# A decoder block on eight cores: the last group of the first MLP pass in halves, x and out pieces in turn, value stores in parts

## The diff under test

Four groups of edits:

- In the last group of MLP pass 0 the second matmuls now run all 16 output blocks of tile 0 and then all 16 of tile 1. The squares, sums and root of the final norm of tile 0, and 11 of its 16 final products, run while tile 1 is in work. The last w_ff2 piece of that group has the fourth ring slot, which is free once the second attention stage is over. The banks of the output projection and of the roots are permuted; the first group of projection 1 no longer waits for all of projection 0's additions.
- On SyncE the w_out pieces of the second projection, the stores of tile 0 and the loads of x tile 3 are asked for in turn, and mTg of tile 3 is loaded among them instead of in pass 0.
- The values of the last x tile are stored in three parts, each as soon as its heads are out of PSUM, instead of in one store after the last.
- Small constants and the k weights are asked for one step later at the start. In both attention stages queries and gate rows are asked for ahead of keys and values; stage 1 starts 6 steps into pass 0 instead of 4, and its second key/value chunk is asked for after the first two MLP groups. The first w_ff pieces of each pass are asked for two additions earlier.

```diff
...
     def halves_in_turn(p, fg):
-        return p == NP - 1 and fg == NFG - 1
+        return fg == NFG - 1
 
...
             return done + 4 * (r + 1)
-        return done + 16 + (48 if halves_in_turn(p, fg) else 8 * (r - 3))
+        if fg == NFG - 1:
+            return done + 16 + (48 if p == NP - 1 else 16 + 4 * (r - 3))
+        return done + 16 + 8 * (r - 3)
 
...
     for piece in range(N_PIECES):
+        if piece == PIECES - 1:
+            slot_of.append(3)
+            before_in_slot.append(-1)
+            loads_through.append(1)
+            continue
         slot = min(range(4 if piece >= PIECES + OUTS else 3), key=slot_free)
...
         early_parts.setdefault(24 + k, []).append(("z0", k))
-    M_LEAD, M_TAIL = 4, 216
+    M_LEAD, M_TAIL = 6, 216
     m_steps = [[] for _ in range(M_LEAD)] + spread(first[4] - first[2], M_TAIL - 1 - M_LEAD) + [[] for _ in range(32 * NFG - M_TAIL + 1)]
...
     def op_banks(tt):
-        return (1, 3, 4) if tt == 0 else (0, 1, 5, 7)
+        return (1, 3, 4) if tt == 0 else (0, 5, 7, 1)
 
...
 
-    FINAL_ROOT = {2: 2, 3: 3, 6: 0, 7: 1, 8: 5}
+    FINAL_ROOT = {2: 1, 3: 2, 6: 0, 7: 1, 8: 5}
 
...
     def sq_no(ev, k):
-        return 32 + 2 * k + ev - 2 if ev in (2, 3) else 16 * ev + k
+        return 16 * ev + k
 
     def add_no(ev, k):
-        return 30 + 2 * (k - 1) + ev - 2 if ev in (2, 3) else 15 * ev + k - 1
+        return 15 * ev + k - 1
 
...
                 load_xq(1, i)
-            for dst, src in ((par[:, 0:1], par_d[:]), (g2col[:], g2col_d[:]), (gacol[:], gacol_d[:]),
-                             (ggcol[:], ggcol_d[:]), (lngcol[:], lngcol_d[:]), (lnbcol[:], lnbcol_d[:]), (gfcol[:], gfcol_d[:]), (wsTf[:], wsT_d[:])):
-                e.dma_start(out=dst, in_=src).then_inc(s_const, 16)
 
...
                     load_xq(oi, i)
+                if oi == 2:
+                    for dst, src in ((par[:, 0:1], par_d[:]), (g2col[:], g2col_d[:]), (gacol[:], gacol_d[:]),
+                                     (ggcol[:], ggcol_d[:]), (lngcol[:], lngcol_d[:]), (lnbcol[:], lnbcol_d[:]), (gfcol[:], gfcol_d[:]), (wsTf[:], wsT_d[:])):
+                        e.dma_start(out=dst, in_=src).then_inc(s_const, 16)
 
...
                     u = unit_of(i)
+                    if n == n_of[q] - 1 and u + 2 < 16 * (st + 1):
+                        q2, h2 = (u + 2) // NH, (u + 2) % NH
+                        e.wait_ge(s_PV, i + 1)
+                        if u >= NH:
+                            load_F(q2, h2)
+                        if q2 == 1 and h2 == 4:
+                            e.wait_ge(s_kst[1], 16 * (NT + 1))
+                        if q2 >= 1 and u + 2 >= NH + 2:
+                            load_q(q2, h2)
+                    if n == n_of[q] - 1 and u in (NH - 3, NH - 2):
+                        e.wait_ge(s_PV, i + 1)
+                        e.wait_ge(s_kst[0], 16 * (NT + 1))
+                        load_q(1, u - NH + 3)
                     if n == n_of[q] - 1 or items[i + 1][4] != items[i][4]:
...
                         c += 1
-                    if n == n_of[q] - 1 and u + 2 < 16 * (st + 1):
-                        q2, h2 = (u + 2) // NH, (u + 2) % NH
-                        e.wait_ge(s_PV, i + 1)
-                        if u >= NH:
-                            load_F(q2, h2)
-                        if q2 == 1 and h2 in (0, 4):
-                            e.wait_ge(s_kst[h2 // 4], 16 * (NT + 1))
-                        if q2 >= 1:
-                            load_q(q2, h2)
                     if (q, h, n) in ((1, 2, 0), (3, 1, 1)):
...
             e.wait_ge(s_kst[1], 16 * NT)
-            e.wait_ge(s_vst, 16 * NT)
+            e.wait_ge(s_vst, 16 * (NT + 2))
             load_kv(0, 2, 0)
...
             e.wait_ge(s_mst, 16 * NCH)
+            load_q(2, 0)
+            load_F(2, 0)
             load_kv(2, 0, 0)
-            load_F(2, 0)
-            load_q(2, 0)
+            e.wait_ge(s_g, g_f1(0, 0, 1) + 1)
             load_kv(2, 0, 1)
+            load_q(2, 1)
+            load_F(2, 1)
             load_kv(2, 0, 2)
-            load_F(2, 1)
-            load_q(2, 1)
             att = attention_steps(1)
...
                     e.wait_ge(s_mta, 4 * NH)
-                    load_mTg(3)
                 if 32 * NFG - 28 <= un < 32 * NFG - 24:
...
             o2 = p_out(2, 0)
-            for piece in range(o2, o2 + 4):
-                load_out(piece)
+            load_out(o2)
             store_out(0, 0)
+            load_out(o2 + 1)
             store_out(0, 1)
-            load_out(o2 + 4)
             store_out(0, 2)
+            load_out(o2 + 2)
             store_out(0, 3)
-            load_out(o2 + 5)
-            for i in (3, 2, 1, 0):
+            load_out(o2 + 3)
+            for n, i in enumerate((3, 2, 1, 0)):
                 e.wait_ge(s_out[0][i], 16)
                 load_x(3, i)
-                if i == 2:
-                    load_out(o2 + 6)
-            for piece in range(o2 + 7, o2 + OUTS):
+                load_out(o2 + 4 + n)
+                if n == 1:
+                    load_mTg(3)
+            for piece in range(o2 + 8, o2 + OUTS):
                 load_out(piece)
...
                     e.wait_ge(s_wo[slot_of[p]], 16 * loads_through[p])
-                if i >= len(banks):
+                if i >= len(banks) or t == 3:
                     e.wait_ge(s_opa, 16 * t + i - len(banks) + 1)
-                elif t == 3:
-                    e.wait_ge(s_opa, 16 * 3)
+                if t == 1 and i == 3:
+                    e.wait_ge(s_opa, 16)
+                if t == 2 and i == 3:
+                    e.wait_ge(s_fo, 16)
                 bank = ps[banks[i % len(banks)]]
...
             e.wait_ge(s_evA, n_by["A"])
-            gmlp_done(e)
+            e.wait_ge(s_gl, NCH)
+            e.wait_ge(s_gm, N_GM)
             e.wait_ge(s_mT[1], 32)
             for k in range(16):
-                if k == 0:
-                    e.wait_ge(s_opa, 16)
                 outproj(1, k)
...
                         if k == 1:
-                            norm_sum(2)
-                        if k == 5:
                             norm_sum(3)
...
                     if halves_in_turn(p, fg):
-                        for hf, part in ((0, 0), (1, 0), (1, 1)):
+                        for hf, part in ((0, 0), (1, 0), (1, 1))[:2 + p]:
                             for k in range(16):
                                 second(k, hf, part=part)
-                                if hf == 1 and k == (4, 5)[part]:
+                                if p == 0 and hf == 1 and k == 2:
+                                    norm_sum(2)
+                                if p == 1 and hf == 1 and k == (4, 5)[part]:
                                     norm_sum(6 + part)
...
                              func=AF.Copy, scale=Rcol[:, oi, b:b + 1] if oi < NCH else 1.0).then_inc(s_evA, 1)
+
+            def store_last_v(pi):
+                e.wait_ge(s_evA, use_cnt[use_no["v", NT - 1, pi, 3]])
+                h0, heads = V_HEADS[pi]
+                tt = ORDER[NT - 1]
+                e.dma_start(out=Vs[h0:h0 + heads, :, tt % NCH, tt // NCH, :].rearrange("h p x -> p h x"),
+                            in_=vst[:, h0:h0 + heads, :, :].rearrange("p h b d -> p h (b d)")).then_inc(s_vst, 16)
 
...
                             k += 1
+                        if oi == NT - 1:
+                            store_last_v(pi)
                     if oi == 0:
...
                             x_square(1, pr)
-                    if kind != "f":
+                    if kind == "v":
                         store_v(oi)
...
                     e.wait_ge(s_rl, n_f1(ev // 4, NFG - 1, 15))
-                if ev == 2:
+                if ev == 3:
                     e.wait_ge(s_f2e, 32 * NFG)
...
                 else:
-                    norm_rsqrt(2)
+                    norm_rsqrt(3)
                     for k in range(16):
...
                         norm_square(4, k, 2)
-                        if k == 6:
-                            norm_rsqrt(3)
                     for k in range(16):
...
                             square_to_aT(p, fg, n)
-                        elif fg == NFG - 1 and not halves_in_turn(p, fg):
-                            k = n - 16
-                            if k == 0:
-                                e.wait_ge(s_mta, 4 * NH)
-                            for hf in range(2):
-                                e.wait_ge(s_f2e, n_f2(p, fg, k, hf))
-                                norm_square(ev_out(2 * p + hf), k, 2 * p + hf)
                         if p == 0 and un == M_TAIL:
...
                             attention_rsqrt(3)
+                if p == 0:
+                    e.wait_ge(s_mta, 4 * NH)
+                    for hf in range(2):
+                        for k in range(16):
+                            e.wait_ge(s_f2e, n_f2(0, NFG - 1, k, hf))
+                            norm_square(2 + hf, k, hf)
```

(44 more changed lines are left out.)

## The computation

```python
D_MODEL = 2048; BATCH = 4; SEQ = 4096; D_FF = 4 * D_MODEL   # 8 attention heads and 8 gMLP heads of 128

h = rmsnorm(x, norm_mix_g)
z = einsum('bsd,de->bse', h, w_in)                  # q, k, v, forget gates, zu, zv
attn = forgetting_attention(q, k, v, log_f)         # causal, logits + F[t] - F[s], F = cumsum(log f)
gm = chunked_spatial_gating(zu, zv, ...)            # gelu, layernorm, causal mix within chunks of 128
merged = concatenate([rmsnorm(attn), rmsnorm(gm)])
x = x + einsum('bse,ed->bsd', merged, w_out)
h2 = rmsnorm(x, norm_ffn_g)
a = relu(einsum('bsd,df->bsf', h2, w_ff1))
x = x + einsum('bsf,fd->bsd', a * a, w_ff2)
return rmsnorm(x, norm_final_g)
```

## Where the time went without the edit

| | |
|---|---|
| time, median of 3 runs | 3170.2 us (3163.65 to 3520.14) |
| the profiled execution's own time | 3179.16 us |
| its span, slowest core (core 2) | 3177.1 us (cores 3153.2 to 3177.1) |
| PE busy | 3104.8 us, 98% |
| DVE, ACT, POOL busy | 44%, 28%, 32% |
| longest wait of PE | 17.4 us, L836 for Wv<-w_v, at the start |
| chain that ended last | PE 92%, DMA 4%, DVE 2% |

### One profiled run, no edit

The page is one execution under the profiler, slowest core; times in us unless marked ns, Lnnn a source line. Parts: engine busy times, 40 slices in busy tenths (PEclk is TensorE's granted clock), DMA queues, the critical chain, the costliest instruction groups (busy, mean ns, idle before and its releaser), DMA issues.

```text
span 3177.1 us, 46939 instructions; the slowest of 8 cores (3153.2 to 3177.1 us)
## 1 busy us (share of the span) xinstructions
PE 3104.8 (98%) x15265; PEld 1484.4 (47%) x15265; DVE 1404.3 (44%) x2308; ACT 893.9 (28%) x1431; POOL 1018.4 (32%) x1046
## 2 busy tenths in 40 slices
PE   7999999999999999999999999999999999999998
PEld 4555555444444344444444444443444444444445
DVE  4313234763455365656656565435232232233225
ACT  3231303662322234343444434131101000100103
POOL 1342401680003356656555665142200000000005
PEclk9999999999999999999999999999999999999999
DMA  9677445662134555555555544645654344434443
GB/s 206 163 162 166 107 96 105 137 130 59 41 127 173 126 106 101 99 104 103 109 101 101 104 93 88 140 101 197 138 115 77 72 77 80 78 72 77 80 78 122
DMA packets 97354, 350.25 MB, mean 110 GB/s; under 512 B 9952, under 2 KB 36704, under 8 KB 67168
## 3 DMA queue, kind: packets, MB, share of 16 engines
q0 software_dynamic: 25728, 163.62, 29.9%
q1 hardware_dynamic: 51456, 163.71, 18.5%
q10 hardware_dynamic: 19936, 19.92, 1.8%
HBM read 466.73 MB, written 52.49 MB: 163 GB/s over the span
## 4 chain that ended last, share of the span: by engine, by line
PE 92%; DMA 4%; DVE 2%; issue 1%; ACT 1%; SPq 0%; POOL 0%; DVEq 0%; POOLq 0%; ACTq 0%
PE ps L1146 27%; PE ps L1165 27%; PE ps L863 13%; PE ps L816 5%; PE ps L872 3%; PE ps L942 3%; PE ps L930 3%; PE ps L1051 3%; PE ps L1053 3%; PE ps L836 1%; DMA Vs<-vst 1%; DMA Q<-QTs 1%; DMA wring<-w_ff 1%; DMA xq<-x_ext 1%; DVE X L1802 1%
## 5 line engine op out<-in xcount | busy, mean ns | idle before, releaser
L1146 PE MATMUL ps<-h2T,wring 128*128 128x512 bf16 x4096 | 929.4, 380 | 4.8 <-DMA wring<-w_ff 4.8
L1165 PE MATMUL ps<-aT,wringb 128*128 128x512 bf16 (+1 forms) x4224 | 923.9, 373 | 0.3 <-DVE X L1824 0.3
L1165 PEld LDWEIGHTS ps<-aT,wringb 128*128 128x128 bf16 x4224 | 411.9, 98 | 465.2 <-issue 3.5
L1146 PEld LDWEIGHTS ps<-h2T,wring 128*128 128x128 bf16 x4096 | 401.3, 98 | 484.0 <-issue 14.2
L1960 POOL TENSOR_TENSOR accm<-accm,Pm 128x512 f32<-128x512 f32 (+3 forms) x416 | 436.6, 1050 | 208.5 <-ACT Pm L1328 185.1
L1824 DVE TENSOR_TENSOR X<-X,ps 128x512 f32<-128x512 f32 (+1 forms) x528 | 347.2, 668 | 316.9 <-PE ps L1165 316.7
L863 PE MATMUL ps<-hT,W 128*128 128x512 bf16 x2048 | 482.7, 381 | 0.1
L1328 ACT ACTIVATE Pm<-Tm,NEGF 128x512 bf16<-128x512 f32 x448 | 302.7, 676 | 501.8 <-DVE Tm L1582 271.9
L1582 DVE SCALAR_TENSOR_TENSOR Tm<-ps,Fm 128x512 f32<-128x512 f32 x448 | 283.3, 633 | 299.4 <-PE ps L930 262.9
L1448 ACT ACTIVATE aT<-ps 128x512 bf16<-128x512 f32 x256 | 152.2, 594 | 856.9 <-DVE ps L1818 856.3
L1818 DVE SCALAR_TENSOR_TENSOR ps<-ps,R 128x512 f32<-128x512 f32 x256 | 178.8, 698 | 449.0 <-PE ps L1146 447.6
(11 more groups left out here) (173 smaller groups left out, 2186.5 us busy)
## 6 DMA issues: line engine op xcount, KB each, us to landing
wring<-w_ff POOLq DMA_DIRECT2D x64, 1024.0 KB, 9.1
wringb<-w_ff POOLq DMA_DIRECT2D x64, 1024.0 KB, 9.0
wring<-w_out_b SPq DMA_DIRECT2D x26, 1024.0 KB, 5.1
xq<-x_ext SPq DMA_DIRECT2D x16, 1024.0 KB, 15.2
xq<-x_own SPq DMA_DIRECT2D x16, 1024.0 KB, 8.9
X<-x_own SPq DMA_DIRECT2D x16, 1024.0 KB, 13.2
KVm<-KTs SPq DMA_DIRECT2D x56, 256.0 KB, 4.5
KVm<-Vs SPq DMA_DIRECT2D x56, 256.0 KB, 5.8
```

Of the source, the lines that this page charges most:

```text
L1146: ins = e.matmul(ps[PS_FF[m_f1(p, fg, n) % 3]][:], lhsT=wring[slot_of[piece]][:, c, j * 128:(j + 1) * 128], rhs=h2T[hf][:, c, :], start=(i ...
L1165: ins = e.matmul(ps[PS_FF[m % 3]][:, a:z], lhsT=wring2[slot_of[piece]][:, c, j * 128:(j + 1) * 128], rhs=aT[:, hf, c, a:z], start=(c == 0) ...
```

## On the chip

Run time went down by 0.61%.

The changed kernel takes 3147.66 us (median of 6 runs, 3146.34 to 3149.03) against 3166.4 us of the kernel before on the same occasions (median of four executions; 3168.62 us over all six). The ratio is 0.9939 (95% interval 0.9925 to 0.9952), that is 19 us or 0.6% faster. Executions in which some cores ran at a visibly lower clock than their neighbours, which happened to several kernels and to the kernel before alike, are left out of every other median here, while the ratios of the last two experiments still count those with only a pair of cores at 0.986.

The account below looks back on a forecast made before the run. TensorE, busy 98% of the span, was taken as the limit: 14.5 us of waits plus 3 for clock minus 4 for new waits gives 13.5 us, from 3170.2 to about 3157 us. No range was given; the slower case was 3190 us.

Parts of the forecast that it names:

- The term for the w_out pieces: Around the second output projection: 4 of 5.8 us of waits go once pieces, stores and x loads alternate on SyncE.
- The clock term: Around pass 0's start and the second projection on core 2, clock 0.91 and 0.95: 3 us come back as gaps shrink.
- The term for the permuted banks: Output projection's wait for VectorE's additions, 4.4 us, 3.5 of it before tile 1's projection: 3.5 us go.
- The term for the first scores of the second attention stage: First scores of stage 1, 4.5 us wait: 4 us go with key and query loads spread and a start two steps later.
- The term for keys and values in the first attention stage: Stage 0's wait for keys and values, 4.4 us, shrinks by 3 us with the smaller last store.
- The 4 us given back for new waits: New small waits cost 4 us: DMA requests only move, and VectorE gets the final products in a denser stretch.
- The prediction's strongest way to a slower kernel: Tile order holds four w_ff2 pieces until tile 1, second projection's pieces come late; two 10 us gaps give 3190 us.

Follow-up runs that it names:

- the last two experiments: Changed kernel with the last values stored in one piece again: 3151.09 us, ratio 0.9944; kernel before with only the first-stage edits: 3159.94 us, ratio 0.9993.

## Looking back

### Why the prediction was right, and where its terms missed

The main cause of the measured outcome is the pair of output projections ahead of the second MLP pass: from the first matmul of projection 2 to that of pass 1 the middle core took 127.0 us and takes 114.8, 12.2 of the 19.7 us that the stages give together (0.9 of the 12.2 only moved to pass 0). With only the early stages changed this stretch stayed at 126.7 us. With four of SyncE's requests for w_out pieces put earlier in the kernel before, and nothing else, it fell to 119.7 us. With the old order of these requests put back into the changed kernel, so that the last group still ran tile by tile, it took 120.1 us. Each of the two does 6 to 7 us of it, and the 12 us need both. The edits other than the early ones took 17.6 of the 19.5 us off the mean core. For the time of the slowest core the shares are less certain: the same kernel without the early edits was 7.7 us faster than before in two executions, the early edits alone gave 4.5 us, and the two together 19.

- The prediction held that TensorE is the limit and only its gaps can be won, and this was right. The time came at 3147.66 us, 9 us below the forecast of about 3157; the gain was 19 us (ratio 0.9939, 0.9925 to 0.9952) where 13.5 were forecast. Some 4 of the 9 us are the start: 3170.2 us was the median of three executions, and measured beside the changed kernel the kernel before took 3166.4 us.
- The term for the w_out pieces, 4 us for waits that shrink when pieces, stores and x loads are asked for in turn, was the one most too small. It was read from what the list of waits names on one core, 5.8 us. Over the stretch that core had 10.3 us without a matmul and the median core 10.1; 2.3 are left on either. The cause was named rightly, that stores, pieces and x loads queue on one engine. On core 5 the fifth piece was asked for 16 us after the fourth, behind two stores that wait for final products, where a piece lasts 6.9 us. Full DMA engines added to it: the seventh and eighth pieces were asked for 19 and 22 us ahead and still came late. What the tile-by-tile order gives here by running the final products early, 6 us, had no term of its own.
- The clock term (3 us back from time at half clock) was too small as well. The mean loss at half clock was 17.4 us per core and is 10.0, on core 2 32.0 and now 7.8. It was cut down with the argument that it is a matter of the core; but all eight cores had time at 0.50 in the first projections and seven of eight in the second ones. On core 5 a gap of 3.45 us between projections 0 and 1 was followed by 6.8 us at half clock, so 3.4 us were added to it.
- The term for the permuted banks (3.5 us, a wait of the projection for VectorE's additions) was right as a wait: 4.7 us idle in that stage became 1.2 on each core. With the clock behind it the stage gave 5.9 us, and 5.7 when the banks were changed alone.
- The term for the first scores of the second attention stage (4 us) named a wrong cause. The row is `PE ps L930 <- DMA wring<-w_ff: 4.5`, a load of MLP weights, and the prediction put it down to key and query loads instead. With those loads and the start of the stage put back as they were in the changed kernel, the idle time at the start of pass 0 stayed at 1.7 or 2.1 us on every core. With them changed in the kernel before, and GpSimd's requests left as they were, PE still waited for w_ff pieces, 4.4 us on one core, now at the matmuls that read them and no longer at the scores. So it was luck that the wait went as forecast. What took it away is the seam ahead, or the moment at which GpSimd asks for the first w_ff pieces: on core 2 pass 0 starts at 1065.1 us before and the second piece is asked for at 1066.9; after, it starts at 1045.2 and the piece was asked for at 1037.7. With the banks alone changed no wait there was over 2.0 us, in one profiled execution, which points to the seam but does not settle it; the requests of GpSimd were not changed alone. The 4.5 us were also those of core 2; the median core had 1.9 us idle there.
- The term for keys and values in the first attention stage (3 us) was near for the middle core and missed what it does to the metric. The stage gave 4.2 us in the median, but on core 5, the slowest after, the waits for values in it grew from none to 6.0 us. With the edits of the first stages undone (GpSimd's earlier w_ff requests stayed) the changed kernel took 3157.9 and 3159.7 us in two executions, 11 us longer, while its mean core was 1.9 us slower. The stage then took 196 to 211.5 us, and the slowest core in it was the slowest of all. The metric takes the worst of eight cores; these waits differ from core to core.
- The 4 us given back for new waits were about right. In its last group pass 0 now runs tile by tile, which needs a w_ff2 piece every 6.9 us instead of every 13.8, and four of the eight cores now wait 3.6 to 3.9 us for the third. Pass 0 grew by 3.3 us in the median, of which 0.9 is a sum of the norm that moved there from the projection.
- The prediction's strongest way to a slower kernel, w_out pieces that come late because tile by tile holds all w_ff2 pieces of the last group, did not happen: in the changed kernel PE waits at most 2.3 us for w_out pieces.

The new wait, in the timeline of PE on core 5 after:

```profile
2068.67 13.98 PE L1177 MATMUL ps<-aT,wringb 128*128 128x512 bf16 x64
2086.54 20.84 PE L1177 MATMUL ps<-aT,wringb 128*128 128x512 bf16 x88 [3.89 <-DMA wringb<-w_ff]
```

and GpSimd's requests there:

```profile
2055.56 0.53 POOL L1970 DMA_DIRECT2D wringb<-w_ff  x1 [13.29 <-PE ps L1158]
2069.37 1.16 POOL L1970 DMA_DIRECT2D wringb<-w_ff  x2 [13.29 <-PE ps L1158]
```

The fourth piece has a slot that was free long before, but stands behind the third in the queue, and both are asked for together. Asking for it first was not tried.

### What to carry to other kernels

In a queue with one program order, look for a request that nothing but its place holds back: here weight pieces stood behind stores that waited for another engine's late work. Mend both the place and the late work; each alone gave 6 to 7 us of 12. Price a gap with the clock behind it, and on several cores judge a seam by the scatter it causes: leaving out a group of edits cost 2 us on the mean core and about 11 on the slowest (two executions), and the same group added alone gave 2.8 and 4.5 us. And take the name in a wait's row as the first suspect before putting another in its place.

### What was not expected of the hardware

- On core 5 before, the granted clock fell to 0.50 behind a gap of 2.04 us in TensorE's work, while one of 1.35 us left it at 1.00. Gaps that short had not been expected to count. Gaps of about 2 us go either way: after the change, at the same place, core 6 had 2.01 us and then matmuls at half clock (a mean of 0.69 from 2163 to 2168 us), and core 0 had 1.98 us and stayed at 1.00.
